# Four in-place score buffers in an attention stage, and the diagonals of a convolution built by one engine

## The edit

The ring of diagonals holds 24 and ScalarE builds all of them. The scores of a unit are written into one of four buffers (the two of `scores`, `kn` and `sq`), and exponential, normalisation and transposition work in place there. TensorE does both V products of the group before ahead of a group's transpositions, and no longer waits for the last output copies at the end of a half. ScalarE takes a group's exponentials two by two; VectorE puts one normalisation between the scores. The conversion of x (one pair of chunks at a time) goes into the groups of the first half.

```diff
-DIAGS = 16
+DIAGS = 24
...
-        probs = [kn[:, :, :].rearrange("p b d -> p (b d)")[:, 0:NG * SEQ],
-                 sq[:, :, :].rearrange("p b d -> p (b d)")[:, 0:NG * SEQ]]
+        unit_buf = [scores[:, 0, :], scores[:, 1, :]] + [t[:, :, :].rearrange("p b d -> p (b d)")[:, 0:NG * SEQ] for t in (kn, sq)]
...  TensorE
-                    pe.wait_ge(diag_p if n % 2 else diag_a, n // 2 + 1)
+                    pe.wait_ge(diag_done, n + 1)
...
-                j0, j1 = n0 // 2, (n0 + nu) // 2
-                qk(j0)
-                for j in range(j0, j1, 2):
-                    head, _ = unit(2 * j)
-                    qk(j + 1)
-                    if j > j0:
-                        pv(head - 1)
-                    probs_transposes(2 * j)
-                    probs_transposes(2 * j + 1)
-                    probs_transposes(2 * j + 2)
-                    if j + 2 < j1:
-                        qk(j + 2)
-                    probs_transposes(2 * j + 3)
-                    pv(head)
-                pv(head + 1)
-                pe.wait_ge(at_o, 4 * (half + 1))
+                q0, q1 = n0 // 4, (n0 + nu) // 4
+                qk(2 * q0)
+                for q in range(q0, q1):
+                    qk(2 * q + 1)
+                    if q > q0:
+                        pv(2 * q - 2)
+                        pv(2 * q - 1)
+                    for n in range(4 * q, 4 * q + 3):
+                        probs_transposes(n)
+                    if q + 1 < q1:
+                        qk(2 * q + 2)
+                    probs_transposes(4 * q + 3)
+                pv(2 * q1 - 2)
+                pv(2 * q1 - 1)
...  ScalarE
-                    for n in range(0, DIAGS, 2):
+                    for n in range(DIAGS):
                         diag_out(n)
...
-                if half == 0:
-                    for c in range(2):
-                        kept_hi(c, C_AN, qkv_slab(0, 8, 1))
...
+            def weigh(n):
+                nk = P * (unit(n)[1] + 1)
+                e = unit_buf[n % 4][:, 0:NG * nk]
+                act.wait_ge(at_add, n + 1)
+                nc.scalar.activation(e, e, ACT.Exp, scale=-1.0, bias=small[:, 20 + n % 4:21 + n % 4],
+                                     accum_out=small[:, 24 + n % 4:25 + n % 4]).then_inc(at_exp, 1)
...
+                for q in range(n0 // 4, (n0 + nu) // 4):
+                    weigh(4 * q)
+                    weigh(4 * q + 1)
+                    if 4 * q > n0:
+                        probs_out(4 * q - 1)
+                    weigh(4 * q + 2)
+                    weigh(4 * q + 3)
+                    if 4 * q > n0:
+                        o_out(q - 1)
+                    for n in range(4 * q, 4 * q + 3):
+                        probs_out(n)
+                    if half == 0:
+                        kept_pair(q, C_AN)
+                    elif q != 6:
+                        o_hi((4, 5, 7).index(q))
+                probs_out(n0 + nu - 1)
...  GpSimd
-            for n, (k, t) in enumerate(PE_TAPS):
-                if n % 2:
-                    if n >= DIAGS:
-                        pool.wait_ge(diag_used, n - DIAGS + 1)
-                    nc.gpsimd.tensor_scalar(diag[:, n % DIAGS, :], ident[:, :], cols[:, k, t:t + 1], None, ALU.mult).then_inc(diag_p, 1)
...  VectorE
+                    n = 4 * q
                     soft(n)
                     soft(n + 1)
                     normalise(n)
+                    soft(n + 2)
                     normalise(n + 1)
+                    soft(n + 3)
+                    if half == 0 and n > n0:
+                        x_lo_pair(E_QKV + 2, q - 1, C_AN, from_kept)
+                    elif half and q in (5, 6):
+                        o_lo(q - 5)
+                    normalise(n + 2)
+                    normalise(n + 3)
```

More of the change, by code:

```diff
@@ L296, in build @@
         glu_sig, glu_u, glu_tr, glu_t = sem("glu_sig"), sem("glu_u"), sem("glu_tr"), sem("glu_t")
-        diag_a, diag_p, diag_used, conv_out = (sem(n) for n in ("diag_a", "diag_p", "diag_used", "conv_out"))
+        diag_done, diag_used, conv_out = (sem(n) for n in ("diag_done", "diag_used", "conv_out"))
         conv_done, conv_tr, var_done, lnsd_done = sem("conv_done"), sem("conv_tr"), sem("var_done"), sem("lnsd_done")
@@ L681, in head_transposes @@
                 pe.wait_ge(pr_kn, n + 1)
+                if half and m == 0:
+                    pe.wait_ge(at_o, 4)
                 if n >= 2:
@@ L698, in project @@
                             pe.wait_ge(pr_sq, mm - 1)
-                    if m in (0, 3):
-                        pe.wait_ge(xt_lo_done, 4 * (event + (m == 3)) + 2 * kh + 2)
-                    slab_mm(S_KVQ + 18 * half + i, 4 * kh, 4, 512, kh == 0, kh == 1, blocks(2 * (mm % 2), 512))
+                    slab_mm(S_KVQ + 18 * half + i, 4 * kh, 4, 512, kh == 0, kh == 1, blocks(2 * (mm % 2), 512),
+                            event={0: event, 3: event + 1}.get(m))
                     if half == 0 and i == 0:
@@ L729, in probs_transposes @@
                 for q in range(NG * (b + 1)):
-                    ins = transpose(turned(n)[:, q * P:q * P + P], probs[n % 2][:, q * P:q * P + P])
+                    ins = transpose(turned(n)[:, q * P:q * P + P], unit_buf[n % 4][:, q * P:q * P + P])
                 ins.then_inc(at_tr, 1)
@@ L930, in x_kept, with kept_pair @@
                     nc.scalar.copy(x_t[:, 2 * pair:2 * pair + 2, :], tb[:, pair, :].rearrange("p (k t) -> p k t", k=2)).then_inc(x_t_done, 1)
+            def kept_pair(pair, col):
+                act.wait_ge(x_t_done, pair + 1)
+                for kk in range(2):
+                    k = 2 * pair + kk
+                    ins = nc.scalar.activation(xt_hi[:, k, :], x_t[:, k, :], ACT.Copy, scale=cols[:, k, col:col + 1])
+                ins.then_inc(xt_hi_done, 1)
             def kept_hi(c, col, free):
@@ L935, in kept_hi @@
                 for pair in range(2 * c, 2 * c + 2):
[L936 to L940, removed]
+                    kept_pair(pair, col)
             act.dma_start(ident[:, :], a["c_ident"]).then_inc(consts_in, 16)
@@ L968, in diag_out @@
                     act.wait_ge(diag_used, n - DIAGS + 1)
-                nc.scalar.activation(diag[:, n % DIAGS, :], ident[:, :], ACT.Copy, scale=cols[:, k, t:t + 1]).then_inc(diag_a, 1)
+                nc.scalar.activation(diag[:, n % DIAGS, :], ident[:, :], ACT.Copy, scale=cols[:, k, t:t + 1]).then_inc(diag_done, 1)
             for c in range(2):
                 if c:
-                    for n in range(0, DIAGS, 2):
+                    for n in range(DIAGS):
                         diag_out(n)
@@ L986, in _ @@
             for n, (k, t) in enumerate(PE_TAPS):
-                if n % 2 == 0 and n >= DIAGS:
+                if n >= DIAGS:
                     diag_out(n)
@@ L1123, in _ @@
                 n0 = nu * half
[L1124 to L1136, removed]
+                wait_slab(act, qkv_slab(half, 8, 1))
+                for q in range(n0 // 4, (n0 + nu) // 4):
[14 more added lines that the diff above has]
+                probs_out(n0 + nu - 1)
                 split_to(S_KVQ + 18 * (half + 1) + 3)
-                for n in range(n0 + nu - 2, n0 + nu):
-                    probs_out(n)
                 o_out((n0 + nu) // 4 - 1)
@@ L1219, in _ @@
         def _(pool):
-            pool.wait_ge(consts_in, 16)
-            pool.wait_ge(cols_in, 16)
-            for n, (k, t) in enumerate(PE_TAPS):
-                if n % 2:
-                    if n >= DIAGS:
-                        pool.wait_ge(diag_used, n - DIAGS + 1)
-                    nc.gpsimd.tensor_scalar(diag[:, n % DIAGS, :], ident[:, :], cols[:, k, t:t + 1], None, ALU.mult).then_inc(diag_p, 1)
             G = nc.gpsimd
@@ L1345, in to_xt, with x_lo_pair @@
                     ins.then_inc(xt_lo_done, 1)
+            def x_lo_pair(event, pair, col, src):
+                dve.wait_ge(xt_hi_done, 4 * event + pair + 1)
+                for kk in range(2):
+                    k = 2 * pair + kk
+                    ins = V.scalar_tensor_tensor(xt_lo[:, k, :], src(pair, kk), cols[:, k, col:col + 1],
+                                                 xt_hi[:, k, :].bitcast(f32), ALU.mult, ALU.subtract)
+                ins.then_inc(xt_lo_done, 1)
             def x_lo(event, c, col, src):
                 for pair in range(2 * c, 2 * c + 2):
[L1350 to L1355, removed]
+                    x_lo_pair(event, pair, col, src)
             def from_bank(pair, kk):
@@ L1517, in project @@
                     ins.then_inc(pr_kn, 1)
-                if half == 0:
-                    for c in range(2):
-                        x_lo(E_QKV + 2, c, C_AN, from_kept)
             def soft(n):
@@ L1530, in soft @@
                     dve.wait_ge(bias_t_in[h % 3], 16 * (h // 3 + 1))
-                if n >= 2:
-                    dve.wait_ge(at_exp, n - 1)
-                sc = scores[:, n % 2, 0:NG * nk].rearrange("p (g k) -> p g k", g=NG)
```

(19 more changed lines are left out.)

## The computation

```python
# layer 0, token mixer: depthwise convolution, 31 taps
u = a * sigmoid(gate)                        # of rmsnorm(x) @ w_in + b_in
u = conv_depthwise_causal(u, dw_w) + dw_b    # 1024 channels, 31 taps
x = x + silu(layernorm(u)) @ w_out + b_out
...
# layer 1: per head, over the three groups g
sc = einsum('qd,kd->qk', q_g, k_g) * scale + band_bias_g
p = exp(sc - m); o_g = p @ v_g / den; lse_g = m + log(den)
o = sum over g of softmax(lse)_g * o_g       # one softmax over all three groups
x = x + o @ w_o
# q from rmsnorm(x, attn_norm), k and v from rmsnorm(x, kv_norm)
x = x + sum over the two chosen experts of gate_e * swiglu_e(rmsnorm(x))
```

## Baseline

| | |
|---|---|
| time, median of 3 | 1693.18 us (1691.8 to 1693.83) |
| the profiled execution's own time | 1693.5 us |
| its span | 1691.7 us |
| TensorE busy | 1612.0 us (95%) |
| VectorE busy | 1247.5 us (74%) |
| ScalarE busy | 1071.8 us (63%) |
| GpSimd busy | 95.9 us (6%) |
| mean granted clock of TensorE | 0.975 of full |
| chain that ended last | PE 83%, DVE 6%, DMA 4%, ACT 3% |

### One profiled run, no edit

The page is one execution under the profiler, slowest core; times in us unless marked ns, Lnnn a source line. Parts: engine busy times, 40 slices in busy tenths (PEclk is TensorE's granted clock), DMA queues, the critical chain, the costliest instruction groups (busy, mean ns, idle before and its releaser), DMA issues.

```text
span 1691.7 us, 20600 instructions
## 1 busy us (share of the span) xinstructions
PE 1612.0 (95%) x7664; PEld 1337.9 (79%) x7664; DVE 1247.5 (74%) x1063; ACT 1071.8 (63%) x959; POOL 95.9 (6%) x125
## 2 busy tenths in 40 slices
PE   8989999999879987899999999999999999999995
PEld 5778999878658875788888888888888888888884
DVE  4986555466545644488898799898898898997996
ACT  5436444455544544477777777777877777777773
POOL 1280000000000000170000000000000000000000
PEclk9999999999889998899999999999999999999997
DMA  7203656546454532389999999999999999999996
GB/s 280 83 1 103 208 191 235 202 160 227 168 204 152 198 119 78 116 317 398 379 383 389 359 388 380 375 379 382 378 384 375 362 389 362 380 390 369 383 377 231
DMA packets 67477, 475.05 MB, mean 281 GB/s; under 512 B 5474, under 2 KB 5986, under 8 KB 15843
## 3 DMA queue, kind: packets, MB, share of 16 engines
q1 hardware_dynamic: 63362, 465.23, 72.5%
q10 hardware_dynamic: 2914, 4.96, 0.8%
q0 software_dynamic: 1152, 4.19, 0.7%
HBM read 467.03 MB, written 15.73 MB: 285 GB/s over the span
## 4 chain that ended last, share of the span: by engine, by line
PE 83%; DVE 6%; DMA 4%; ACT 3%; issue 2%; POOL 1%; ACTq 0%; POOLq 0%; DVEq 0%; SPq 0%
PE acc L818 16%; PE acc L813 15%; PE acc L814 15%; PE acc L506 9%; PE acc L511 9%; PE acc L507 9%; PE tb L495 5%; DVE sb_w_lo L1313 3%; DMA sb_raw<-in_gate_up 2%; PE acc L555 2%; PE tb L743 2%; ACT sb_w_hi L880 1%; PE acc L719 1%; DVE sb_conv_t L1397 1%; DMA sb_raw<-in_down 1%
## 5 line engine op out<-in xcount | busy, mean ns | idle before, releaser
L1313 DVE TENSOR_TENSOR sb_w_lo<-sb_raw,sb_w_hi 128x2048 fp32r<-128x2048 f32 (+2 forms) x434 | 957.6, 2233 | 285.2 <-ACT sb_w_hi L880 282.9
L880 ACT CAST sb_w_hi<-sb_raw 128x2048 fp32r<-128x2048 f32 (+2 forms) x434 | 801.6, 1867 | 304.7 <-PE acc L511 128.1
L813 PE MATMUL acc<-sb_w_hi,sb_xs_hi 128*128 128x512 f32 x896 | 354.6, 396 | 2.6 <-DVE sb_xs_lo L1616 2.5
L814 PE MATMUL acc<-sb_w_hi,sb_xs_lo 128*128 128x512 f32 x896 | 349.7, 390 | 0.0
L506 PE MATMUL acc<-sb_w_hi,sb_xt_hi 128*128 128x512 f32 (+1 forms) x672 | 247.7, 370 | 3.1 <-issue 1.8
L507 PE MATMUL acc<-sb_w_hi,sb_xt_lo 128*128 128x512 f32 (+1 forms) x672 | 245.3, 367 | 0.0
L818 PE MATMUL acc<-sb_w_lo,sb_xs_hi 128*128 128x512 f32 x896 | 241.8, 392 | 1.7 <-DVE sb_w_lo L1313 1.7
L818 PEld LDWEIGHTS acc<-sb_w_lo,sb_xs_hi 128*128 128x128 f32 x896 | 166.8, 188 | 41.6 <-DVE sb_w_lo L1313 7.3
L813 PEld LDWEIGHTS acc<-sb_w_hi,sb_xs_hi 128*128 128x128 f32 x896 | 168.3, 188 | 39.4 <-ACT sb_w_hi L880 2.9
L814 PEld LDWEIGHTS acc<-sb_w_hi,sb_xs_lo 128*128 128x128 f32 x896 | 168.5, 188 | 33.7
L813 PE MATMUL acc<-sb_w_hi,sb_aet_hi 128*128 128x512 f32 x448 | 175.2, 391 | 0.0
(11 more groups left out here) (199 smaller groups left out, 1170.7 us busy)
## 6 DMA issues: line engine op xcount, KB each, us to landing
sb_raw<-in_gate_up SPq DMA_DIRECT2D x113, 2048.0 KB, 9.6
sb_raw<-in_down SPq DMA_DIRECT2D x56, 2048.0 KB, 9.8
sb_raw<-in_fixed SPq DMA_DIRECT2D x31, 2048.0 KB, 7.6
sb_raw<-in_fixed SPq DMA_DIRECT2D x16, 1376.0 KB, 6.0
sb_bias_t<-in_bias SPq DMA_DIRECT2D x16, 384.0 KB, 3.6
sb_x_slot<-x_slots SPq DMA_DIRECT2D x8, 512.0 KB, 10.2
y_slots<-sb_y_e ACTq DMA_DIRECT2D x8, 512.0 KB, 8.3
sb_raw<-in_fixed SPq DMA_DIRECT2D x2, 1024.0 KB, 8.2
```

The lines of the kernel that those rows point to most:

```text
L813: nc.tensor.matmul(o, xh[:, k0 + kk, :], wh[:, kk, col], start=first and kk == 0, stop=False)
L814: nc.tensor.matmul(o, xl[:, k0 + kk, :], wh[:, kk, col], start=False, stop=False)
L880: nc.scalar.copy(w_hi[:, slab.ring, 0:n], raw[:, slab.raw, 0:n]).then_inc(hi_done, 1)
L1313: V.tensor_tensor(w_lo[:, slab.ring, 0:n], raw[:, slab.raw, 0:n], w_hi[:, slab.ring, 0:n].bitcast(f32), ALU.subtract).then_inc(lo_done, 1)
```

## Forecast, written ahead of the run

The prediction took TensorE, which everything waits for and which is idle part of the time, as the bound; 6 + 3 + 10 + 1 + 6 = 26 us gave 1667 us, range 1657 to 1679 us.

## Timing with the edit

Faster: a run takes 1.8% less time than it did.

The changed kernel takes 1661.47 us (median, 1660.2 to 1665.6) against 1692.96 us of the kernel before on the same chip: 31.5 us less, a ratio of 0.9818 with a 95% interval of 0.9804 to 0.9833.

What follows compares the result with a forecast made beforehand.

Steps and rivals of the forecast that it cites:

- Convolution, forecast 6 us: Convolution taps: TensorE ends about 9.5 us earlier without GpSimd's diagonals, but VectorE's 6.37 us idle limits it; 6 us counted.
- A loss of clock while TensorE waits for VectorE: End of the convolution: TensorE may lose some clock waiting for VectorE; no separate size, within the 6 us counted.
- The conversion of x, forecast 3 us: Attention, first half: eight conversions, 3.29 us ahead of the first exponential, fit into idle time between the heads; 3 us.
- The groups, forecast 1.3 us in each of eight, 10 us: Attention, groups of four units: the 2.29 us normalisation wait is hidden, about 1 us of PSUM copy waits stays; 10 us.
- the waits for the last output copies: End of each attention half: TensorE no longer waits for the last output copy; 0.5 us per half, 1 us.
- the strongest way to slower: Attention: softmax chain sets the period, both V products only add 35 us against 9 gained, 1719 us; slower got 0.04.
- The clock, forecast 6 us: Both attention halves: fewer gaps, so TensorE's granted clock of 0.80 and 0.84 falls less often; 6 us in both together.
- The gain passes through the experts: After the attention: later work and its loads are released in order, so the whole 26 us should reach the end.

Runs made afterwards that it cites:

- the convolution's part alone: Kernel before with only the ring of 24 diagonals, all built by ScalarE, none by GpSimd: 1684.85 us, ratio 0.9936.
- the attention's part alone: Changed kernel with the ring back at 16 diagonals and GpSimd building the odd ones again: 1668.15 us, ratio 0.9832.

## Looking back

### Why the prediction held, and which of its terms did not

**The outcome.** 26 us were forecast (1667 us), 31.5 came (1661.47 us). The main cause is the attention: its two halves went from 59.96 and 55.47 us to 45.04 and 45.00 us, 25.4 us, because TensorE waits 11.0 us less in them and is busy 14.5 us less, most of that by a higher clock. The second is the convolution with 7.5 us. With the convolution's part alone the kernel's taps became 7.4 us shorter and the attention stayed as it was; with the attention's part alone its halves took 44.39 and 44.65 us. Between the two profiled executions, 32.9 us apart, the rest is 3.5 us at the start and 0.8 us between the convolution and the attention, less 4.2 us behind the attention.

**Convolution, forecast 6 us.** The step was that TensorE's 7.03 us stall on GpSimd and the low clock behind it go away, but VectorE, idle for only 6.37 us before its last statistics, lets no more through. That is what happened: VectorE's idle time went to nothing, and its own taps became quicker by 24.76 - 23.86 = 0.9 us without GpSimd beside them, together 7.3 us. A loss of clock while TensorE waits for VectorE was set against it; none showed beyond the old one: the 16 transpositions behind that wait took 3.34 us before and after, though the wait grew from 1.76 to 3.79 us.

**The conversion of x, forecast 3 us.** Put back ahead of the first exponential in the changed kernel, it costs 2.8 us in the first half.

**The groups, forecast 1.3 us in each of eight, 10 us.** The step was that four buffers and both V products ahead hide the wait for a normalisation and leave about 1 us of waits for copies. The mechanism was right. The wait of 2.29 us for a normalisation is gone, and the expected wait for a copy is there, with 0.71 us; at full clock a group's idle time fell from 2.40 to 1.00 us, 1.4 us. But not all eight groups gain it: in the first one of a half, which has no V products yet, TensorE waits 3.8 us in the changed kernel where it waited 1.7 and 2.0 us in the kernel before. Of the 11.0 us of idle time that the two halves lost, 2.9 are the conversion's and 0.9 the waits for the last output copies (two of 0.46 us, forecast 1 us), so that about 7 are left for the groups. With one V product back behind the transpositions the halves take 52.09 and 53.50 us; with both ahead and two in-place buffers instead of four they take 70.48 and 70.22 us, longer than before. The latter is the strongest way to slower that the prediction named, both V products standing ahead while the softmax chain sets the pace: VectorE waits 6.69 us for a buffer there.

**The clock, forecast 6 us: the term that was mis-sized.** The forecast said that full speed would save about 8 us of busy time in each half, and counted 6 of these 16. That low clock was a cost of its own, a run shows: filling the waits of the old kernel with idle transpositions, and moving nothing else, raised the granted clock from 0.80 and 0.85 to 1.00 and took 14.2 us out of the two halves. In the changed kernel the clock is 0.92 in both; TensorE's 87.4 us of busy time in the two halves became 72.9 us, 14.5 us less, of which about 10 are the clock's. The change did not get all of it: in the first group of each half the granted clock is still 0.76 and 0.75.

**The V products side by side, not forecast.** The other 4 us or so of that busy time come from the order of the V products. Two that follow each other take 3.45 us and one alone 2.09 us, so that at a clock of 1.00 a group's busy time fell from 9.08 to 8.38 us; with one V product back behind the transpositions it is 9.05 us.

**The sum.** The attention's 25.4 us are about 10 us of clock, 4 us of V products side by side and 11 us of waits, against 6, nothing and 14 forecast. That the total came out near the forecast is in part luck: the waits were put too high and the clock too low, and of what was not counted, the V products and the start gave time and the stages behind the attention took some.

**The gain passes through the experts.** Nearly: of the 37.1 us that the changed kernel is ahead at the end of the second half, 1.6 us go in the output projection and router and 2.6 us in the experts. The 2.6 us are not shown to be the change's: with the attention's part alone the experts took 976.2 us, with one V product behind the transpositions 975.6 us, 975.5 us before and 978.0 us in the changed kernel.

**What was not forecast.** 3.5 us at the very start, in code that did not change. It belongs neither to GpSimd nor to the change. The kernel with the attention's part alone, with GpSimd at work there, began the first slab's low products at 20.71 us; the kernel with one V product behind the transpositions, without GpSimd, at 24.23 us. What puts an execution on one side or the other stays open.

### What to carry to other kernels

When an engine whose clock follows its load (TensorE's went from 0.80 to 1.00 here when its waits were filled) waits in short gaps, price the gaps twice: the gap, and the work around it at the lower clock. A test for the second is cheap: fill the gaps with idle work and read the stretch again. Reordering the work of the engine that everything waits for needs the buffers that let the others run ahead; here the four buffers without the new order gave 9.8 us of the attention's 25.4, and the new order with two in-place buffers a loss. Look also at what stands beside what: here two V products of different heads saved 0.7 us where they were neighbours.

### What the runs showed of the hardware

**A stream of VectorE instructions can hold one GpSimd instruction for as long as it lasts.** A diagonal takes GpSimd 0.6 us at its shortest. In the kernel before, one that was issued at 76.07 us took 13.36 us and ended at 89.4 us, as VectorE went from its first chunks of the convolution to the next (88.55 us). With the attention's part alone it was the same again, a stall of 7.03 us. In the profiled execution of the kernel with filled waits it was not released there. The lines of GpSimd, then TensorE and VectorE:

```profile
L1236 POOL TENSOR_SCALAR sb_diag<-sb_ident,sb_cols x5: 597/598/37435, 71.7 to 114.5; 128x128 f32<-128x128 f32 x5
...
113.98 6.94 PE L555 MATMUL tb<-sb_u_t,sb_diag 128*128 128x256 f32 x20 [31.11 <-POOL sb_diag L1236]
...
89.59 23.87 DVE L1407 SCALAR_TENSOR_TENSOR sb_conv_t<-sb_u_t,sb_cols,sb_conv_t 128x256 f32<-128x256 f32 x60
```

It took 37.4 us and ended just behind VectorE's last tap (89.59 + 23.87 = 113.5 us), and TensorE waited 31.11 us. A kernel without GpSimd's diagonals has no such wait. Five of 33 further executions of the kernel before took 1716 to 1723 us, and none of the 32 executions of kernels without these diagonals stood out like this; a longer hold would fit, but no profile of such an execution of the kernel before exists. The Trainium skill ("SBUF — State Buffer", section "SBUF: two separate sides") says that VectorE and GpSimd share a pair of ports as an exclusive lock, held for a whole instruction, and names VectorE instructions with two SBUF inputs against a GpSimd instruction that reads SBUF, which is the case here. The trace agrees that GpSimd blocks, and adds that the block lasted through a stream of up to 36 and 96 VectorE instructions of some 0.4 us, not one.

**The same code starts at two speeds.** Four one-row products with 512 columns each took 3.78 us in the kernel before and 2.03 us in the changed one, and the low products behind them began at 23.93 and 20.43 us. Timelines of TensorE, before:

```profile
14.47 3.78 PE L542 MATMUL acc<-sb_bin_row,sb_ones_row 1*128 1x512 f32 x4
...
23.93 1.99 PE L511 MATMUL acc<-sb_w_lo,sb_xt_hi 128*128 128x512 f32 x8
```

and after:

```profile
14.70 2.03 PE L541 MATMUL acc<-sb_bin_row,sb_ones_row 1*128 1x512 f32 x4
20.43 1.98 PE L510 MATMUL acc<-sb_w_lo,sb_xt_hi 128*128 128x512 f32 x8
```

The granted clock reads 1.00 from 14 to 22 us in both, so it does not tell them apart; the cause stays open.

The stretch behind the attention shows the same: from the first slab product after half 2 to the experts the kernels take either 43.2 to 43.5 us (before, the convolution's part alone, two buffers, filled waits) or 44.8 us (changed, the attention's part alone, one V product behind, conversion ahead). The 32 router products took 3.74 us in the kernel before and 4.81 us in the changed one. A difference of 2 to 4 us between two kernels can be this and nothing else.
